# Eight expert rounds: each down product moved one step later, and the slot list made ahead of the tokens' scaling

### What is the reference?

```python
logits = xf @ w_router                          # 256 tokens, 8 experts
top_logits, top_idx = lax.top_k(logits, 2)
gates = jax.nn.softmax(top_logits, axis=-1)
# tokens are sorted by expert, padded to blocks, then for each block of expert e:
hb = jax.nn.silu(xb @ w_gate[e]) * (xb @ w_up[e])   # 1024 -> 3584
yb = hb @ w_down[e]                                 # 3584 -> 1024
# y * gate is added back to each token's row
```

### Which lines change?

In `round_order` each `down` product moves one step later: step j is now gate j, down j-2, turn j-1, up j. In all rounds but the last, the end is now down 5 as a whole, turn 6, the gathers, down 6, out. In the last round down 5 is still cut in two around turn 6. The condition that kept splits away from the last turn is gone.

On GpSimd `moe_lists` is cut in three. `list_places` (the places of the tokens) runs first, right behind the DMAs, and waits for VectorE's two releases itself; then the four indirect DMAs; then `list_order`; then the scaling of the token rows and their store; and `list_last` (what only the last round needs) comes behind the first fetch of rows.

```diff
     last = FF_STEPS - 1
     order = []
-    for j in range(FF_STEPS + 1):
-        if j < FF_STEPS:
-            order += [(t, "gate", j)]
-        if 1 <= j <= last:
+    for j in range(FF_STEPS):
+        order += [(t, "gate", j)]
+        if j >= 2:
+            order += [(t, "down", j - 2)]
+        if j >= 1:
             order += [(t, "turn", j - 1)]
-        if j < FF_STEPS:
-            order += [(t, "up", j)]
+        order += [(t, "up", j)]
         if j == 1 and t in (LAST, "more"):
             order += [(t, "unplace", 0)]
-        if j == FF_STEPS and t not in (BIG - 1, LAST, "more"):
-            order += [(t + 1, "gather", 0), (t + 1, "gather", 1)]
-        if j == last:
-            order += [(t, "down first", last - 1), (t, "turn", last), (t, "down second", last - 1)]
-        elif j >= 1:
-            order += [(t, "down", j - 1)]
-    if t not in (LAST, "more"):
-        order += [(t, "out", 0)]
-    return order
+    if t in (LAST, "more"):
+        return order + [(t, "down first", last - 1), (t, "turn", last), (t, "down second", last - 1), (t, "down", last)]
+    order += [(t, "down", last - 1), (t, "turn", last)]
+    if t != BIG - 1:
+        order += [(t + 1, "gather", 0), (t + 1, "gather", 1)]
+    return order + [(t, "down", last), (t, "out", 0)]
...
-    pool.wait_ge(k.gain_landed, 16)
-    for t in range(TILES):
-        pool.tensor_tensor(b.scaled[:, t, :], k.h[:, t, :], b.gain, ALU.mult).then_inc(k.rows_scaled, 1)
-    pool.wait_ge(k.rows_scaled, TILES)
-    pool.dma_start(rows.rearrange("(t p) d -> p t d", p=P), b.scaled).then_inc(k.rows_stored, 16)
...
-    moe_lists(k, pool, b)
...
+    list_places(k, pool, b)
     pool.wait_ge(k.places_cleared, 16)
...
+    list_order(k, pool, b)
+    pool.wait_ge(k.gain_landed, 16)
+    for t in range(TILES):
+        pool.tensor_tensor(b.scaled[:, t, :], k.h[:, t, :], b.gain, ALU.mult).then_inc(k.rows_scaled, 1)
+    pool.wait_ge(k.rows_scaled, TILES)
+    pool.dma_start(rows.rearrange("(t p) d -> p t d", p=P), b.scaled).then_inc(k.rows_stored, 16)
     pool.wait_ge(k.places_written, 16 * 2 * TILES)
...
     fetch(BIG)
+    list_last(k, pool, b)
     for t, kind, j in MOE_ORDER:
...
     for index, (t, kind, j) in enumerate(MOE_ORDER):
-        if (kind, j) != ("turn", FF_STEPS - 1):
-            done = split_upto(k, act, done, MOE_GRANULES, index)
+        done = split_upto(k, act, done, MOE_GRANULES, index)
         step(Spot(t), kind, j)
...
-    k.wait_released(v, "totals")
-    v.sem_inc(k.totals_ready, 1)
```

More of the change, by code:

```diff
@@ L797, in __init__ @@
         self.place_of, self.beyond, self.to_spare = small(2 * TILES), small(2 * TILES), small(2 * TILES)
-        self.round_of, self.in_last = small(2 * TILES), small(2 * TILES)
+        self.round_of, self.in_last, self.slot_of = small(2 * TILES), small(2 * TILES), small(2 * TILES)
         self.last_place, self.last_weight = small(TILES), small(TILES)
@@ L902, in __init__ @@
         self.placed = sem("placed")
-        self.totals_ready = sem("totals_ready")
         self.share_done = sem("share_done")
@@ L3670, in moe_pool, with sum_last, list_places @@
     pool.dma_start(k.x[:, :, :], base[0:SEQ, :].rearrange("(t p) d -> p t d", p=P)).then_inc(k.x_back, 16)
-def moe_lists(k, pool, b):
-    steps = k.engine_steps["pool"]
[L3676 to L3685, removed]
+def sum_last(steps, pool, a, out):
+    n = N_EXPERTS // 2
+    while n > 1:
+        steps.link(pool.tensor_tensor(a[:, :, 0:n], a[:, :, 0:n], a[:, :, n:2 * n], ALU.add))
+        n //= 2
+    steps.link(pool.tensor_tensor(out, a[:, :, 0], a[:, :, 1], ALU.add))
+def list_places(k, pool, b):
+    steps = k.engine_steps["pool"]
+    k.wait_released(pool, "places")
+    k.wait_released(pool, "totals")
     steps.link(pool.tensor_scalar(b.key, k.totals, float(N_EXPERTS), None, ALU.mult))
@@ L3689, in moe_lists, with list_order @@
     steps.link(pool.tensor_scalar(b.above, b.above, 0.0, None, ALU.is_gt))
-    sum_last(b.above, k.expert_round)
+    sum_last(steps, pool, b.above, k.expert_round)
+    hot = k.one_hot.rearrange("p t k e -> p (t k) e")
+    steps.link(pool.tensor_tensor(b.by_token, hot, over_groups(k.expert_round, 2 * TILES), ALU.mult))
+    sum_last(steps, pool, b.by_token, k.round_of)
+    for t in range(TILES):
+        steps.link(pool.tensor_tensor(b.by_token[:, 2 * t:2 * t + 2, :], k.one_hot[:, t, :, :], over_groups(k.place[:, 0, t, :], 2), ALU.mult))
+    sum_last(steps, pool, b.by_token, k.place_of)
+    steps.link(pool.tensor_scalar(k.beyond, k.round_of, float(BIG), float(HALF), ALU.is_lt, ALU.mult))
+    steps.link(pool.tensor_scalar(k.beyond, k.beyond, float(HALF), None, ALU.add))
+    steps.link(pool.tensor_tensor(k.beyond, k.place_of, k.beyond, ALU.subtract))
+    steps.link(pool.tensor_scalar(k.beyond, k.beyond, 0.0, None, ALU.is_gt))
+    steps.link(pool.tensor_scalar(k.slot_of, k.round_of, float(P), None, ALU.mult))
+    steps.link(pool.tensor_tensor(k.slot_of, k.slot_of, k.place_of, ALU.add))
+    steps.link(pool.tensor_tensor(k.to_spare, k.spare_place, k.slot_of, ALU.subtract))
+    steps.link(pool.tensor_tensor(k.to_spare, k.to_spare, k.beyond, ALU.mult))
+    steps.link(pool.tensor_tensor(k.slot_of, k.slot_of, k.to_spare, ALU.add))
+    steps.link(pool.tensor_scalar(k.place_row[:, :], k.slot_of, -1.0, None, ALU.add))
+    steps.link(pool.tensor_copy(k.entry, k.own_entry.rearrange("p (t k c) -> p t k c", t=TILES, k=2)))
+    pool.wait_ge(k.share_done, 1)
+    steps.link(pool.tensor_copy(k.entry[:, :, :, 2], k.share.rearrange("p (t k) -> p t k", t=TILES)))
+def list_order(k, pool, b):
+    steps = k.engine_steps["pool"]
+    experts = k.count[:, 0:N_EXPERTS]
     steps.link(pool.tensor_tensor(b.above, over_groups(k.expert_round, N_EXPERTS), over_columns(experts, N_EXPERTS), ALU.subtract))
@@ L3693, in moe_lists, with list_last @@
     steps.link(pool.tensor_tensor(b.above, b.above, over_groups(experts, N_EXPERTS), ALU.mult))
-    sum_last(b.above, b.key)
+    sum_last(steps, pool, b.above, b.key)
     pool.tensor_copy(k.order[:, :], b.key).then_inc(k.order_ready, 1)
+def list_last(k, pool, b):
+    steps = k.engine_steps["pool"]
     steps.link(pool.tensor_scalar(k.cap, k.expert_round, float(BIG), float(HALF), ALU.is_lt, ALU.mult))
@@ L3700, in moe_lists @@
     steps.link(pool.tensor_tensor(k.place[:, 1, :, :], k.place[:, 0, :, :], over_groups(k.cap, TILES), ALU.subtract))
[L3702 to L3714, removed]
     steps.link(pool.tensor_scalar(k.in_last, k.round_of, float(N_EXPERTS - 1), None, ALU.is_equal))
@@ L3733, in moe_lists @@
     pool.sem_inc(k.lists_ready, 1)
+    for i in range(2):
+        k.wait_filled(pool, ("moe", "first", i))
+    for tile in range(TILES):
+        for half in range(2):
+            pool.tensor_scalar(b.placed[:, tile, HALF * half:HALF * (half + 1)], k.count[:, 0:HALF], 1.0, k.last_place[:, tile:tile + 1],
+                               ALU.add, ALU.is_equal).then_inc(k.last_placed, 1)
 def moe_wait_scatter(k, sp, i):
@@ L4145, in moe_vector @@
     for index, (t, kind, j) in enumerate(MOE_ORDER):
-        if (kind, j) != ("turn", FF_STEPS - 1):
-            done = split_upto(k, v, done, MOE_GRANULES, index)
+        done = split_upto(k, v, done, MOE_GRANULES, index)
         step(Spot(t), kind, j)
```

### What does the profiler show before the change?

One profiled execution on the slowest core, in us unless ns is written; L12 is line 12 of the kernel. 1 busy time (PEld: TensorE's weight loads), 2 busy tenths in 40 slices (PEclk: granted clock), 3 DMA queues, 4 the chain that ended last, 5 costly groups with the idle time before them and its releaser, 6 DMA issues.

```text
span 1928.2 us, 23720 instructions
## 1 busy us (share of the span) xinstructions
PE 1793.9 (93%) x8738; PEld 1489.9 (77%) x8738; DVE 1520.3 (79%) x1806; ACT 1233.1 (64%) x1446; POOL 257.7 (13%) x297
## 2 busy tenths in 40 slices
PE   8989988899989899999899999999989998898887
PEld 7877877688879788888878877788777886777766
DVE  7775996858566655455778879988899889999998
ACT  6562145755664453434766778877788778888876
POOL 5113302314011000000008700010001000010100
PEclk9999999899999999999999999999999999999999
DMA  9422334324415255555159999999999999999996
GB/s 359 153 88 88 109 142 147 132 68 173 153 66 197 88 193 180 195 185 186 45 226 359 369 360 413 421 412 391 371 420 414 402 378 386 422 411 421 397 421 280
DMA packets 74298, 512.04 MB, mean 266 GB/s; under 512 B 9393, under 2 KB 9409, under 8 KB 14273
## 3 DMA queue, kind: packets, MB, share of 16 engines
q1 hardware_dynamic: 70736, 498.88, 66.0%
q0 software_dynamic: 3440, 11.58, 2.0%
HBM read 503.08 MB, written 7.36 MB: 265 GB/s over the span
## 4 chain that ended last, share of the span: by engine, by line
PE 57%; DVE 21%; DMA 10%; ACT 7%; issue 3%; POOL 1%; SPq 0%; DVEq 0%; ACTq 0%; POOLq 0%
PE psum L1112 31%; DVE low L1066 13%; DMA raw<-in_moe_weights 10%; PE psum L1506 6%; PE psum L1520 6%; PE psum L1513 6%; ACT high L1063 4%; DVE arena L2245 3%; PE psum L2086 2%; PE psum L1546 1%; PE psum L1551 1%; ACT h L1821 1%; PE psum L3902 0%; PE psum L3905 0%; PE psum L1717 0%
## 5 line engine op out<-in xcount | busy, mean ns | idle before, releaser
L1066 DVE TENSOR_TENSOR low<-raw,high 128x2048 fp32r<-128x2048 f32 x459 | 1038.9, 2286 | 232.2 <-ACT high L1063 228.3
L1063 ACT ACTIVATE high<-raw 128x2048 fp32r<-128x2048 f32 x459 | 873.5, 1911 | 319.0 <-PE psum L1112 156.0
L1112 PE MATMUL psum<-high,yT_high 128*128 128x512 f32 x776 | 223.8, 395 | 4.8 <-issue 1.9
L1112 PE MATMUL psum<-high,yT_low 128*128 128x512 f32 x776 | 219.3, 390 | 0.0
L1112 PE MATMUL psum<-low,yT_high 128*128 128x512 f32 x776 | 212.5, 390 | 0.5 <-DVE low L1066 0.5
L1112 PE MATMUL psum<-low,hT_high 128*128 128x512 f32 x656 | 184.4, 403 | 5.8 <-DVE low L1066 4.7
L1112 PE MATMUL psum<-high,hT_high 128*128 128x512 f32 x656 | 184.8, 404 | 5.3 <-issue 3.8
L1112 PEld LDWEIGHTS psum<-low,yT_high 128*128 128x128 f32 x776 | 145.5, 188 | 31.9 <-DVE low L1066 1.4
L1112 PEld LDWEIGHTS psum<-high,yT_low 128*128 128x128 f32 x776 | 145.6, 188 | 30.9
L1112 PEld LDWEIGHTS psum<-high,yT_high 128*128 128x128 f32 x776 | 142.0, 188 | 33.0 <-issue 4.4
L1112 PEld LDWEIGHTS psum<-low,hT_high 128*128 128x128 f32 x656 | 122.2, 191 | 47.7 <-DVE low L1066 23.0
(11 more groups left out here) (445 smaller groups left out, 2198.4 us busy)
## 6 DMA issues: line engine op xcount, KB each, us to landing
raw<-in_moe_weights SPq DMA_DIRECT2D x336, 1024.0 KB, 9.6
raw<-in_weights SPq DMA_DIRECT2D x132, 1024.0 KB, 4.9
raw<-in_weights SPq DMA_DIRECT2D x2, 896.0 KB, 4.5
raw<-in_weights SPq DMA_DIRECT2D x2, 768.0 KB, 6.1
x<-in_x SPq DMA_DIRECT2D x2, 512.0 KB, 4.2
raw<-in_weights SPq DMA_DIRECT2D x2, 512.0 KB, 3.7
base<-x POOLq DMA_DIRECT2D x1, 1024.0 KB, 6.6
rows<-arena POOLq DMA_DIRECT2D x1, 1024.0 KB, 5.0
```

What stands on the lines that cost most here:

```text
L1063: eng.activation(high, raw, ACT.Copy).then_inc(k.high_ready, 1)
L1066: eng.tensor_tensor(low, raw, high.bitcast(F32), ALU.subtract).then_inc(k.low_ready, 1)
L1112: last = pe.matmul(out, lhs[:, c, :], rhs[:, c, :], start=start and c == 0, stop=stop and c == chunks - 1)
```

### What were the times without the change?

| | |
|---|---|
| profiled execution | 1930.08 us, of it the span from first to last instruction 1928.2 us |
| the layer with the experts | about 1009 us to the end of the span |
| TensorE (PE) busy | 1793.9 us, 93% of the span |
| VectorE (DVE) busy | 1520.3 us, 79% |
| ScalarE (ACT) busy | 1233.1 us, 64% |
| GpSimd (POOL) busy | 257.7 us, 13% |
| low halves, L1066 | 459 operations, mean 2286 ns |
| high halves, L1063 | 459 operations, mean 1911 ns |
| DMA of expert weights, L3526 | 336 of 1024 KB |

### What happened to the run time?

New time over old: 1.0131, so slower.

The changed kernel takes 1953.68 us (median of 4 runs, 1949.55 to 1959.36), the kernel before 1929.10 in the same runs: a ratio of 1.0131 [1.0104, 1.0158]. It is slower by 24.6 us, where 22.5 had been worked out. The execution that was profiled took 1953.8 us, its span is 1952.0.

The account below looks back on a forecast made before the run. Whole rounds were taken as bound by TensorE, half rounds by the weights' ring and VectorE within 2%. 12.6 + 7.0 + 1.4 + 12.5 - 6.5 - 2 - 1.4 - 1.1 = +22.5 us gave 1952 us, range 1936 to 1966.

Parts of the forecast that it names:

- the ends of W1 to W3, H1 and H2: TensorE idles ahead of down 6 in W1 to W3, 12.6 us; later ends of H1 and H2 delay W2 and W3, 7.0 us.
- what H3 and H4 lose: Later down 6 at these ends delays H4 and H5, mostly soaked up by six slots: 0.7 us each, 1.4 us.
- what comes back in H1 to H3: Weights get ahead during the pauses, so these half rounds run faster: 0.5, 3 and 3 us, -6.5 us in all.
- The clock: Lower TensorE clock behind five idle stretches at round ends: 2.5 us each, 12.5 us, bounds 0 and 17.
- Nothing for the later down inside a round: Inside rounds: the 30 turn waits of 1.6 us go, but TensorE waits for parts instead, value 0.
- The gain of 2 us in H4 and H5 by the clock: In H4 and H5 fewer idle stretches followed by a lower clock: a gain of 2 us, bounds 0 and 5.
- The 1.1 us put down for the last round's end: At the last round's end down 5's first part no longer waits for turn 5: chain about 1.1 us shorter.
- The scaling was to be hidden: GpSimd's scaling, moved inside W1, meets two splits made ahead; a delay of 2.1 us is hidden, up to 2 if not.
- That the half rounds were paced by TensorE's waits (1918): Rival: TensorE gives slots up late in half rounds, 10 us of turn waits come back, about 1918 us; chance 0.09.
- That the pauses are swallowed (1937): Rival: clock stays high behind the pauses at round ends and slots give back 7.5 us, +7.6, 1937 us; chance 0.15.
- That nothing comes back (1969): Rival: clock loss 17 us, H4 and H5 lose 3.5 each, H1 to H3 no faster, +39, 1969 us; chance 0.11.
- The last rival: Turn waits inside rounds stay as waits for the part take their name; no time change, chance inside each case.

Follow-up runs that it names:

- the fill: Changed kernel with 24 more small matmuls of TensorE ahead of down 6 at the six ends that have gathers: 1948.77 us, again 1948.11 us.
- e3_tail: Changed kernel with down 5 of every round cut in two around turn 6 again, down still one step later: 1921.48 us, again 1926.73 us.
- Experiment 5: Changed kernel with down 5 cut around turn 6 in whole rounds W1 to W3 alone, half rounds as changed: 1940.80 us against 1925.85 before.
- e2_pool: Changed kernel with the old round order, so GpSimd's new order alone: 1926.08 us against 1925.89 before, ratio 0.9999.
- e1_order: Kernel before with the new round order alone, GpSimd's work as before: 1957.86 us against 1925.89, ratio 1.0174.

### Why was the prediction right, and where it was not?

The sign and the mechanism held: late splits ahead of the last turn, idle stretches of TensorE, a lower clock behind them; +22.5 us forecast, +24.6 and +27.6 measured in two series of runs. That the sum came so near is in part luck. It holds misses that cancel in part: the ends of W1 to W3, H1 and H2 with their lower clock were put 3.5 us too high; against that, what H3 and H4 lose was put 4.6 us too low, what comes back in H1 to H3 3.6 us too high, and two small gains of 2 and 1.1 us were not seen.

**The ends of W1 to W3, H1 and H2: the pauses right, the clock too high.** Forecast 12.6 + 7.0 + 12.5 = 32.1 us; the five ends grew by 5.0 + 6.7 + 6.4 + 6.6 + 8.2 = 32.9. Of that, 3 x 0.7 + 2 x 1.1 = 4.3 is the turn that only moved across the boundary, so the loss is 28.6. The idle stretches ahead of down 6 are 3.62, 3.62 and 4.49 us in W1 to W3 (forecast 3.9, 3.9, 4.8), and down 6 comes 3.6 us later at a half end (forecast 3.5): together 18.9 against 19.6. The clock was put at 12.5 us. Behind four of the five pauses it was low for 3.4 us, of which the fill won back 1.65 at H1, W2 and H2 and 0.5 at W1. Behind W3's it was low for 6.8 us; half of the 5.37 busy ones is 2.7, an estimate. That is 8.2 us. It is the term that varies most: in the second profile of the changed kernel the clock was low for 6.8 us behind H2 and H4 as well, and their ends were 17.0 and 17.3 us instead of 16.1 and 16.2.

The Trainium skill (TensorE: Matmul & The Clock Gate, "Why this matters for your kernels") asks for no idle gaps of TensorE. By that rule the term would have been 17 us. The trace agrees that each of the seven pauses, of 3.35 to 4.49 us, was followed by the lower clock; it does not agree with the price of 3.4 us per pause that had been put with it.

**The ends of H3 and H4: the term that was mis-sized.** Forecast 0.7 each, since "the weights set the pace there and six slots soak up a good part". Measured, each of the two ends is 6.7 us longer, as every half end is, 5.6 of it a loss and 1.1 the moved turn. Some comes back: against e3_tail, which has the same order inside a round and no pauses, H4 is 94.4 instead of 98.5 us (3.0 without the moved turn) and H5 99.0 instead of 101.2. That leaves 2.6 and 3.4 us, 6.0 instead of 1.4; the second profiles of both kernels give 6.0 too. The step that failed is "six slots soak up a good part". That the weights set the pace there was right, and it is why the pause costs. The stages at the ends of H3 and H4, first in e3_tail, then in the changed kernel:

```profile
1694.90:1704.40 9.50, 8.72 (x37) 6.35 (x35) 9.50 (x8) 9.40 (x9) 2.85 (x1) 1.00 1.02 423
1802.90:1812.40 9.50, 8.75 (x37) 6.36 (x35) 9.50 (x8) 9.40 (x9) 2.83 (x1) 1.00 1.01 420
...
1715.70:1731.90 16.20, 11.95 (x44) 9.25 (x44) 10.86 (x10) 9.85 (x11) 1.76 (x1) 0.89 0.95 371
1826.30:1842.50 16.20, 12.23 (x44) 9.22 (x44) 10.76 (x11) 9.77 (x11) 2.10 (x1) 0.89 0.90 361
```

Inside H4 the DMA moves 415 to 416 GB/s with a pause ahead and without one. In the longer ends of the changed kernel it moves 371 and 361 GB/s, where e3_tail has 423 and 420: no split frees a slot for part of the pause. (At the end of H1 VectorE's last split is over at 1247.49, and ScalarE begins the next one, the high half, only at 1251.98.) Over 16.2 us that is 1.7 and 2.1 us of the pace of 415, the larger part of the 2.6 and 3.4. Behind a pause the insides of H2 to H4 are 94.3 to 94.9 us, the pace of the ring itself (38 parts at 14.91 / 6 are 94.4), so there is nothing faster with which to make that up. Experiment 5 agrees in the sum: 19.8 us for all four half ends (some 2 of them its longer low clock), where the forecast has 7.0 + 1.4 + 5.0 for the clock = 13.4; the three whole ends are worth 12.4 there, where it has 12.6 + 7.5 - 6.5 = 13.6.

**What comes back in H1 to H3: less than forecast.** Forecast -0.5, -3 and -3. Against before the insides fell by 1.8, 3.4 and 3.2, of which 1.1 each is the moved turn, so 0.7, 2.3 and 2.1 us. But the rounds of before were long in that one profile. Against e3_tail it is -0.4, 0.6 and 2.7, and -0.1, 0.7 and 2.3 between the second profiles. H3's term was right, H2's was not; together 2.9 us instead of 6.5.

**Nothing for the later down inside a round: right, but "the 30 waits should go" was wrong.** 25 went, and waits for a part took their place. One of about 1.6 us per half round stayed, ahead of down 5 (1.68 us at 1238.74 in H1): up 6 is the last product of the first kind, no gate stands behind it, and so turn 5 has one product less to hide behind than the others. The gap at the half ends is 3.35 to 3.48 us and not "some 5", as TensorE had idled already. Neither moved the time.

**The gain of 2 us in H4 and H5 by the clock: not seen.** The mechanism came: over H4 and H5 the clock is 1.00 in e3_tail and 0.97 to 0.98 in e2_pool, which has the old order inside a round. The time did not follow: H4 has 98.5 us in e3_tail and 98.8 in e2_pool, H5 101.2 and 100.9. Before had 101.4 in H4; that much is the spread from one execution to the next. The 1.1 us put down for the last round's end do not show either: H5 is no shorter with the new order, and from part 41's low half to the end of the span it is 10.5 us instead of 10.0.

**GpSimd: right at the start, wrong in W1.** The start came 1.3 us sooner (forecast 1.4), with the first two splits at 4.49 us. The scaling was to be hidden; by two comparisons it costs W1 0.6 to 1.2 us (its inside is 106.8 in the changed kernel against 106.2 in e1_order, and 108.3 in e2_pool against 107.1 before), of which the changed kernel's profile shows one wait of 0.2 us on TensorE, e2_pool's one of 0.9. The order of the experts was ready near 1051, not 1060; both are far ahead of its use. The sum of all this is within what the runs can't tell from nothing, 0.9999 and 0.9991.

The Trainium skill (SBUF — State Buffer, "SBUF: two separate sides") lets VectorE wait for a whole operation of GpSimd, which made W1 about 3 us longer by that rule. The trace shows a part of it: splits of 4.16 and 3.90 us beside scaling operations of 3.4 us, so 1.9 and 1.6 us longer than the usual 2.29, and W1 lost 0.6 to 1.2 of those 3 us.

**The rivals.** That the half rounds were paced by TensorE's waits (1918) falls with e3_tail: 37.9 us of waits taken away, and the layer as long. That the pauses are swallowed (1937) falls with the clock of 0.50 to 0.52 behind them. That nothing comes back (1969) falls with H2 to H4: 94.3 to 94.9 us behind a pause, and without one 96.0 to 98.8, or 94.9 to 97.7 when the moved turn is taken out. The last rival, that the waits stay under another name, was in part so, and as it said, it changed no time.

Left open: why the same pause is followed by 3.4 us at the lower clock in one profile and by 6.8 in another; why the fill wins only 0.5 us at W1's end; and 0.2 to 0.4 us in each of the five ends.

### What carries over to other kernels?

Where two engines serve both bulk work made ahead and a small product that a third engine waits for, the small one has to stand ahead of any bulk item that could be late; count the items between request and answer in each in-order queue, and not only the order on the engine that waits. Halving a product to put a turn between its halves looks like a nicety; together with the split held back behind the turn it covered a pause of 3.4 to 4.5 us at each of seven places. Waits on an engine that isn't the limit can be removed by the dozen, 38 us here, for nothing. And a pause on one that is not the limit can still cost half of what it takes, if the queue that is the limit runs short of free buffers in it.

### What did the runs show of the hardware?

- A pause of TensorE of 3.35 to 3.75 us at the end of a round was followed by the lower clock each time, for 3.4 us in most places and for 6.8 in others. 24 matmuls that compute nothing, put into it, kept the clock at 1.00 and made the layer shorter: 934.1 to 924.7 and 934.5 to 924.7 us.
- In this kernel a split of VectorE (2.29 us alone) beside a scaling operation of GpSimd took 3.90 and 4.16 us.
- A pause can be worth something: with some 4.5 us less at the end of W1 the layer was 0.8 us shorter in one kernel and 0.9 longer in another.
